# An expert item's result combined by four fp32 matmuls in place of eight fp32r matmuls

### What does this kernel compute?

```python
def moe_swiglu(h, w_router, w_gate, w_up, w_down):
    logits = (h @ w_router).astype(jnp.float32)
    top_val, top_idx = lax.top_k(logits, TOP_K)            # TOP_K = 2
    wts = jax.nn.softmax(top_val, axis=-1)
    gates = jnp.sum(jax.nn.one_hot(top_idx, N_EXPERTS, dtype=jnp.float32) * wts[..., None], axis=-2)
    gates = gates.astype(h.dtype)
    out = jnp.zeros_like(h)
    for e in range(N_EXPERTS):                             # w_gate[e], w_up[e]: 1024 x 3584
        out = out + gates[..., e:e + 1] * swiglu(h, w_gate[e], w_up[e], w_down[e])
    return out
```

### What does the change do?

The result of an item is copied once, as fp32, into y (before: ScalarE's fp32r copy y_hi, then VectorE's two subtractions into y_lo). selT becomes fp32. Each quarter of the combine is one fp32 matmul of 512 columns where it was two fp32r matmuls, and TensorE waits for the copy (yhi) instead of the subtractions (ylo). At the end of each item of the last loop TensorE has two more waits, on evictions of the gather.

```diff
-        y_hi = sb("y_hi", [P, D], F32R, s4)
-        y_lo = sb("y_lo", [P, D], F32R, s4)
+        y = sb("y", [P, D], F32, s4)
         sel = sb("sel", [P, NT, 2 * P], F32R, s4)
-        selT = sb("selT", [P, 2, SEQ], F32R, s4)
+        selT = sb("selT", [P, 2, SEQ], F32, s4)
...
                 for hf in range(2):
-                    ins = A(y_hi[:, hf * H:(hf + 1) * H], B[2 + hf][:, :], ACT.Copy)
+                    ins = A(y[:, hf * H:(hf + 1) * H], B[2 + hf][:, :], ACT.Copy)
                 ins.then_inc(S["yhi"], 1)
...
-            def y_low(i):
-                dve.wait_ge(S["yhi"], i + 1)
-                for hf in range(2):
-                    c = slice(hf * H, (hf + 1) * H)
-                    ins = TT(y_lo[:, c], B[2 + hf][:, :], y_hi[:, c].bitcast(F32), ALU.subtract)
-                ins.then_inc(S["ylo"], 1)
-
...
                 take_lo(U_MOE + 3, turns)
-                y_low(i)
                 take_lo(U_MOE + 4, turns)
...
-            y_low(n_items)
             all_turns = n_items * FE_STEPS
...
-                pe.wait_ge(S["ylo"], i + 1)
+                pe.wait_ge(S["yhi"], i + 1)
                 for k, (t, hf) in enumerate(QUARTERS):
-                    for n, v in enumerate((y_hi, y_lo)):
-                        ins = mm(COMB[k][:, :], selT[:, before, t * P:(t + 1) * P], v[:, hf * H:(hf + 1) * H], n == 0, n == 1)
+                    ins = mm(COMB[k][:, :], selT[:, before, t * P:(t + 1) * P], y[:, hf * H:(hf + 1) * H], True, True)
                     if last:
                         ins.then_inc(S["last_comb"], 1)
...
                 item(i, i * FE_STEPS, 1, 1, k=i - 2, g=i - 2, held=i * 4 - 12)
+                pe.wait_ge(S["geh"], i * 4 - 8)
+                pe.wait_ge(S["gel"], i * 4 - 8)
             combine(n_items + 0, 1, True)
```

More of the change, by code:

```diff
@@ L304, in trunk @@
                 "w_done wdt_hi_done xg_hi_done xg_lo_done y_clear acc_added gcur_done wdt_in wdt_lo_done win_evac win_in cmask_ready bias_made wr_in wr_ready "
-                "x_in x_ready xg_ready xs_copied xs_turned y_copied y_pe yhi ylo "
+                "x_in x_ready xg_ready xs_copied xs_turned y_copied y_pe yhi "
         ).split():
@@ L608, in _ @@
             pool.memset(acc[:, :, :], 0.0).then_inc(S["moe_consts"], 1)
-            pool.memset(selT[:, :, :].bitcast(F32), 0.0).then_inc(S["moe_init"], 1)
+            pool.memset(selT[:, :, :], 0.0).then_inc(S["moe_init"], 1)
             load_p(1)
```

### What does the profiler show before the change?

The page is one execution under the profiler, slowest core; times in us unless marked ns, Lnnn a source line. Parts: engine busy times, 40 slices in busy tenths (PEclk is TensorE's granted clock), DMA queues, the critical chain, the costliest instruction groups (busy, mean ns, idle before and its releaser), DMA issues.

```text
span 1704.1 us, 22330 instructions
## 1 busy us (share of the span) xinstructions
PE 1588.5 (93%) x8179; PEld 1353.0 (79%) x8179; DVE 1292.4 (76%) x1188; ACT 1064.6 (62%) x1021; POOL 70.1 (4%) x99
## 2 busy tenths in 40 slices
PE   6998889999798688999999999999999999999986
PEld 6987779998697367887888878888878888878875
DVE  4698645555644747888888888889889889889884
ACT  5564354444644545776777776777767777767764
POOL 3061010000000010000000000000000000000000
PEclk9997699999999877999999999999999999999998
DMA  8430266654545034999998999999999999999950
GB/s 302 147 119 30 94 173 210 197 172 156 183 137 193 6 106 138 381 372 319 380 373 306 378 373 327 383 357 319 382 358 338 376 332 356 375 340 343 382 213 25
DMA packets 201691, 445.28 MB, mean 261 GB/s; under 512 B 7182, under 2 KB 29946, under 8 KB 201642
## 3 DMA queue, kind: packets, MB, share of 16 engines
q1 hardware_dynamic: 199434, 437.34, 72.2%
q0 software_dynamic: 2208, 7.27, 1.8%
HBM read 443.51 MB, written 1.08 MB: 261 GB/s over the span
## 4 chain that ended last, share of the span: by engine, by line
PE 80%; DVE 12%; ACT 4%; issue 3%; DMA 1%; DVEq 0%; SPq 0%; POOL 0%; ACTq 0%
PE bank L1677 78%; DVE lo L1041 4%; ACT hi L636 2%; PE bank L2096 1%; ACT xn L650 1%; DVE kT L1340 1%; DMA raw<-in_e_w_in 1%; DVE xn L1089 1%; DVE acc L1604 1%; DVE nmax L1469 1%; DVE sc L1467 0%; DVE eT_lo L1589 0%; PE bank L1998 0%; DVE cout L1248 0%; ACT hT_hi L673 0%
## 5 line engine op out<-in xcount | busy, mean ns | idle before, releaser
L1041 DVE TENSOR_TENSOR lo<-raw,hi 128x2048 fp32r<-128x2048 f32 x415 | 950.5, 2295 | 244.0 <-ACT hi L636 243.7
L636 ACT ACTIVATE hi<-raw 128x2048 fp32r<-128x2048 f32 x415 | 795.5, 1918 | 383.7 <-PE bank L1677 380.8
L1677 PE MATMUL bank<-hi,he_hi 128*128 128x512 f32 x896 | 355.1, 396 | 1.7 <-DVE he_lo L1578 1.0
L1677 PE MATMUL bank<-hi,he_lo 128*128 128x512 f32 x896 | 350.0, 391 | 0.0
L1677 PE MATMUL bank<-lo,he_hi 128*128 128x512 f32 x896 | 349.7, 390 | 0.0
L1677 PEld LDWEIGHTS bank<-hi,he_hi 128*128 128x128 f32 x896 | 168.8, 188 | 37.8 <-DVE lo L1041 3.2
L1677 PEld LDWEIGHTS bank<-hi,he_lo 128*128 128x128 f32 x896 | 168.6, 188 | 35.9
L1677 PEld LDWEIGHTS bank<-lo,he_hi 128*128 128x128 f32 x896 | 169.0, 189 | 33.7
L1677 PE MATMUL bank<-hi,eT_hi 128*128 128x512 f32 x448 | 177.0, 395 | 8.2 <-DVE eT_lo L1589 8.0
L1677 PE MATMUL bank<-hT_hi,hi 128*128 128x256 f32 x640 | 182.8, 286 | 0.6 <-DVE lo L1041 0.6
L1677 PE MATMUL bank<-hT_lo,hi 128*128 128x256 f32 x640 | 182.0, 284 | 0.0
(11 more groups left out here) (388 smaller groups left out, 1591.0 us busy)
## 6 DMA issues: line engine op xcount, KB each, us to landing
raw<-in_o_w_exp_gate SPq DMA_DIRECT2D x112, 1024.0 KB, 5.3
raw<-in_o_w_exp_up SPq DMA_DIRECT2D x112, 1024.0 KB, 5.4
raw<-in_o_w_exp_down SPq DMA_DIRECT2D x112, 1024.0 KB, 5.4
raw<-in_e_w_in SPq DMA_DIRECT2D x16, 1024.0 KB, 7.0
raw<-in_o_w_qkv SPq DMA_DIRECT2D x12, 1024.0 KB, 5.1
raw<-in_e_w_ffn_gate SPq DMA_DIRECT2D x11, 1024.0 KB, 5.4
raw<-in_e_w_ffn_up SPq DMA_DIRECT2D x11, 1024.0 KB, 5.3
raw<-in_e_w_ffn_down SPq DMA_DIRECT2D x11, 1024.0 KB, 4.9
```

The costliest lines, as they stand in the source:

```text
L636: A(hi[u % SPLIT][:, :], raw[u % RAW][:, :], ACT.Copy).then_inc(S["hi_ready"], 1)
L1041: TT(lo[u % SPLIT][:, :], raw[u % RAW][:, :], hi[u % SPLIT][:, :].bitcast(F32), ALU.subtract).then_inc(S["lo_ready"], 1)
L1677: return pe.matmul(o, l, r, start=first, stop=last, skip_group_check=True)
```

### How long did it take before?

| what | value |
|---|---|
| median of 3 runs | 1706.67 us (1702.96 to 1707.99) |
| profiled execution, its own time | 1705.88 us |
| span of the profile | 1704.1 us |
| TensorE matmul, busy | 1588.5 us (93%) |
| TensorE weight load, busy | 1353.0 us (79%) |
| VectorE, busy | 1292.4 us (76%) |
| ScalarE, busy | 1064.6 us (62%) |
| chain that ended last, TensorE's share | 80% |

### What happened to the run time?

Change in run time: +0.42%.

The kernel after takes 1714.45 us, the median of 15 runs (1709.26 to 1716.2), against 1707.07 us for the kernel before in 15 runs beside it: a ratio of 1.0042 (95% interval 1.0033 to 1.005), 7.4 us slower. The profiled execution took 1715.28 us, with a span of 1713.5 us.

What follows compares the result with a forecast made beforehand. The prediction took TensorE, busy 121.00 of 123 us, to set the time: 1706.7 + 14.6 for nine longer combines - 1.4 at the last wait gives 1719.9, less a few tenths 1719.5 us, 8 times in 10 between 1713.5 and 1726.

Steps and rivals of the forecast that it cites:

- an fp32 matmul of 512 columns would cost two records: In each combine on TensorE: 0.43 us a record, 3.45 us for eight, 1.6 us more than the fp32r combine's 1.81.
- the 14.6 of the sum: Nine combines on TensorE, each 1.6 us longer with fp32 matmuls: 14.6 us added to the kernel.
- The half-width matmuls at 0.12 us a record: Attention output's 256-column fp32 records; if a full-array rate, combine keeps 1.8 us, kernel about 1705 us; within 0.3% given 0.07.
- the last combine would gain: At the program's last combine: waiting for the plain copy instead of 2.82 us for y_lo returns some 1.4 us once.
- the two added waits: TensorE's waits on geh and gel: they stand behind evictions long made and cost nothing.
- nothing hides the longer combine: At each combine's end: the product's turn follows at once, so the added TensorE time, 14.6 us for nine, is unhidden.
- VectorE's head start: On VectorE, spared two subtractions of 1.28 us at each combine: may return a few tenths, hence 1719.5 instead of 1719.9 us.
- The fall of the clock in the longer fp32 stretch: At each combine on TensorE: a clock falling during the longer fp32 run would add up to 1 to 2 us.

### Why was the prediction right, and where it was off?

The main cause of the slowdown is the combine's time on TensorE. A combine of four fp32 matmuls of 512 columns takes 3.43 us where eight fp32r ones took 1.82, in nine combines 14.1 us more. With the form of the matmuls alone changed and VectorE's subtractions kept, the kernel took 1715.7 us against 1706.6; with each fp32 matmul issued twice it took 1745.5, 31.0 us over the kernel after, for nine times 3.43 us. Of the 14.1 us, 3.4 filled pauses that TensorE had before, 1.6 came back at the last combine's wait, and 1.6 at a stretch of higher clock whose cause is open.

The forecast was 12.8 us more, and 7.4 came. The 1714.5 us lie inside the stated range of 1713.5 to 1726, one microsecond above its lower end, and nothing in its sum led so low: that part of the agreement is the width of the range.

- That an fp32 matmul of 512 columns would cost two records of about 0.43 us each, taken from fp32 matmuls of 256 columns at 0.216 us a record in a full array, was right: eight records take 3.43 us, and 3.45 was forecast. (Nine times 3.45 less 1.81 is 14.8 us and not the 14.6 of the sum; the measured difference is 14.1, since the last combine grew by only 1.2.) The half-width matmuls at 0.12 us a record were not a price for a full array. The Trainium skill, page "FP8 and Floating Point Precision", section "TensorE Precision Notes", gives true fp32 four passes through the array. The trace comes near it, with 0.86 us for one fp32 matmul against 0.227 us for one fp32r matmul, 3.8 times.
- That the last combine would gain by waiting for the copy and not for y_lo was right: forecast 1.4 us, measured 1.6 (the wait went from 2.82 to 1.25 us). With only the subtractions taken out, the whole kernel gained 1.3 us.
- That the two added waits, on evictions of the gather, would cost nothing was right: they are in the kernels of four and eight fp32r matmuls without subtractions too, which took 1704.6 and 1705.4 us against 1706.6. The kernel with an fp32 combine and the subtractions kept does not have them, and its seven stretches from one combine to the next ahead of the last item are as long as those of the kernel after, within 0.04 us.
- That nothing hides the longer combine, so that all 14.6 us reach the end, was the step that failed. TensorE's 121.0 busy us out of 123 were read as an engine without pauses. It had pauses of 0.4 to 0.6 us behind nearly every combine, 3.4 us in all, in which its weight load waited for VectorE to split a unit. The longer combine filled them: VectorE had 1.6 us more to split units in, and gate and up behind it took 11.0 us as elsewhere. Conversely, with four fp32r matmuls and a combine of 0.91 us a pause grew from 0.21 to 1.15 us, and the kernel took 1704.6 us, 0.8 less than with 1.82 us.
- That VectorE's head start, the time spared by the subtractions, might return a few tenths was not borne out. With the subtractions gone and the combine unchanged, all fifteen waits for a unit stayed (11.5 us); with the subtractions kept and the combine longer, twelve of them went (6.5 us left). Ahead of the product VectorE already stood idle for TensorE, 0.59 us, and the spared work made that 1.2 us and added 0.5 us of idle time ahead of the unit before it.
- The fall of the clock in the longer fp32 stretch, which the prediction named as a risk of 1 to 2 us at each combine, did not come in the kernel after: the granted clock stands at 1.00 in the window around a combine, eight combines took 3.43 us each and the last 3.13. It came in one combine of another run: with the fp32 combine and the subtractions kept, the last combine stood idle 2.82 us for y_lo, its clock fell to half on the way, and it took 4.83 us.
- A term that the prediction did not have is the clock behind an idle time of 2.13 us in the seventh item: half before, full after, which gave 1.6 us back. Its cause stays open. From the first combine to the end of the last, the profiles of the three kernels with an fp32r combine have three stretches at half clock each. Of those with an fp32 combine, the kernel after and the one with doubled matmuls have two, and the one with the subtractions kept has three, the third in its last combine. The one with doubled matmuls has half clock in the seventh item, as before, and full clock in the fifth. No run changes the clock alone, so it is not shown that the 1.6 us belong to the change.

Together: 14.1 less 3.4, less 1.6, less 1.6 gives 7.5 us in the profiles, where the stretch with the combines grew by 7.6, and the medians differ by 7.4.

### What carries over to other kernels?

Before pricing work added to a busy engine, compare the same block of instructions in different places of the loop: 11.1 to 11.55 us behind a combine against 11.00 elsewhere showed slack that the busy share hid. Look for it in the waits of the weight load, since a matmul's modelled end covers a short pause. Work taken from an engine helps only behind the point where it last waited for another; where it is idle ahead of such a point, what is spared turns into idle time.

### What did the runs show of the hardware?

An fp32 matmul leaves two records in the profile, and each takes nearly twice as long as an fp32r record: 0.43 us for 512 columns against 0.227. Equal counts of records (8179 in both) therefore hide a combine of 3.43 us in place of 1.82. The Trainium skill, page "Perfetto Trace Analysis", section "Identifying the Most-Contended Engine", warns that matmul busy share is not a good measure of how near TensorE is to its limit, since pipelined instructions look smaller in the trace. The trace agrees that it misleads, though here by covering pauses: the busy time was 121.0 and 121.05 of 123 us with and without them. After idle times of 2.13 to 2.14 us in the seventh item the granted clock fell to half in four of six profiles and stayed full in two, so the length of a stall alone did not decide what it cost: 7.19 us for a down before, 5.57 after. Behind idle times of 1.94 to 1.95 us the clock was half in the first item of all six profiles, and full in the third item of all six.
